# Slot and weight rows of a grouped mixture of experts, spread by four wide products with diagonals

## The edit

Each row is now made by one product of 288 columns: the stationary operand is the all-ones matrix, and the moving one a diagonal matrix for each tile, the identity times the tile's values, which VectorE writes. There are four such products instead of twenty-four. The weights are computed ahead of the slots, right after the choice of experts, and their two products stand ahead of the first gather; the two products of the slots stay behind the transposes. The rows lie in PSUM banks 0 and 2 (slots) and 1 and 3 (weights), and the semaphore `route_ready` counts to 3.

```diff
--- before.py
+++ after.py
@@ -233,6 +233,8 @@
         selT = cut("moe", T)
         slot_row = cut("moe", 2, T)
         wt_row = cut("moe", 2, T)
+        wt_diag = stat[:, :, :]
+        slot_diag = vt.rearrange("p a b -> p (a b)")[:, 0:2 * T].rearrange("p (k t) -> p k t", k=2)
         extra = [hT[:, :, :].rearrange("p a b -> p (a b)")[:, 0:UK * D], big[:, :, :].rearrange("p a b -> p (a b)")[:, 0:UK * D]]
         extra += [cut("moe", UK * D) for _ in range(NEXTRA - 2)]
         assert used["moe"] <= cbt_start
@@ -749,6 +751,9 @@
                 mod_turn(7, kd[:, 1, :]).then_inc(V.mod2_fold, 1)
 
                 pe.wait_ge(V.h2_copied, 5)
+                pe.wait_ge(V.route_ready, 1)
+                for k in range(2):
+                    mm(ps[:, 1 + 2 * k, 0:T], ones, wt_diag[:, k, :], True, True)
 
                 def gather(bank):
                     for t in range(2):
@@ -787,13 +792,10 @@
                 gather(BANK_A).then_inc(V.g0_done, 1)
                 pe.wait_ge(V.x0_copied, 1)
                 transposes(BANK_B, xtok).then_inc(V.g0_done, 1)
-                pe.wait_ge(V.route_ready, 2)
+                pe.wait_ge(V.route_ready, 3)
                 for k in range(2):
-                    for bank, val in ((k, slots), (2 + k, wts)):
-                        for t, (t0, m) in enumerate(TILES):
-                            last = mm(ps[:, bank, t0:t0 + m], val[0:m, k, t:t + 1].to_broadcast([m, P]), ident[0:m, 0:m], True, True)
+                    last = mm(ps[:, 2 * k, 0:T], ones, slot_diag[:, k, :], True, True)
                 last.then_inc(V.g0_done, 1)
-                pe.wait_ge(V.route_ready, 1)
                 pe.sem_inc(mix_over, 1)
                 pe.reg_mov(nn, 0)
 
@@ -1004,7 +1006,7 @@
                 a(xtok, ps[:, BANK_A, 0:GW]).then_inc(V.x0_copied, 1)
                 act.wait_ge(V.g0_done, 2)
                 a(xg, ps[:, BANK_B, 0:GW]).then_inc(V.xg_copied, 1)
-                act.wait_ge(V.route_ready, 1)
+                act.wait_ge(V.route_ready, 2)
                 act.sem_inc(mix_over, 1)
                 nb = act.value_load(nsubi[0:1, E:E + 1], min_val=E, max_val=MAXBLK)
                 with act.Fori(0, nb) as n:
@@ -1374,6 +1376,17 @@
                 v.tensor_copy(mcum[:, 0:E], M[:, 0:E])
                 v.tensor_tensor(mcum[:, E:2 * E], M[:, 0:E], M[:, E:2 * E], ALU.add).then_inc(V.m_ready, 1)
 
+                def spread(diag, val):
+                    v.tensor_tensor(diag[:, :, 0:SEQ].rearrange("p k (t s) -> p k t s", t=2), ident.unsqueeze(1).unsqueeze(1).to_broadcast([P, 2, 2, P]),
+                                    val[:, :, 0:2].unsqueeze(3).to_broadcast([P, 2, 2, P]), ALU.mult)
+                    return v.tensor_tensor(diag[:, :, SEQ:T], bc(ident[:, 0:NS], 2), val[:, :, 2:3].to_broadcast([P, 2, NS]), ALU.mult)
+
+                tt(col(12), col(11), col(2), ALU.add)
+                ch.link(v.reciprocal(col(12), col(12)))
+                v.tensor_tensor(wts[:, 0, :], col(11), col(12), ALU.mult)
+                ch.link(v.tensor_tensor(wts[:, 1, :], col(2), col(12), ALU.mult))
+                spread(wt_diag, wts).then_inc(V.route_ready, 1)
+
                 pos = ps[:, 2, 0:3 * E].rearrange("p (t e) -> p t e", t=3)
                 dve.wait_ge(V.pos_done, 1)
                 ch.link(v.scalar_tensor_tensor(slot0, pos[:, :, 0], 1000.0, r3(10)[:, :, 0], ALU.add, ALU.mult))
@@ -1410,23 +1423,22 @@
                 for k in range(2):
                     last = v.tensor_reduce(slots[:, k, :], r3(3 + 4 * k), AX.X, ALU.add)
                 last.then_inc(V.route_ready, 1)
-                tt(col(12), col(11), col(2), ALU.add)
-                ch.link(v.reciprocal(col(12), col(12)))
-                v.tensor_tensor(wts[:, 0, :], col(11), col(12), ALU.mult)
-                v.tensor_tensor(wts[:, 1, :], col(2), col(12), ALU.mult).then_inc(V.route_ready, 1)
+                dve.wait_ge(V.route_ready, 2)
+                spread(slot_diag, slots).then_inc(V.route_ready, 1)
                 v.tensor_scalar(slots_next[:, :, :], slots[:, :, :], -float(BLK), None, ALU.add)
                 v.tensor_scalar(prow, C("prow"), -float(BLK), None, ALU.add)
                 dve.wait_ge(V.mod2_fold, 3)
                 add_turned(7, 5).then_inc(V.mod2_added, 1)
                 dve.wait_ge(V.mod2_added, 4)
-                dve.wait_ge(V.route_ready, 1)
+                dve.wait_ge(V.route_ready, 2)
                 dve.sem_inc(routed, 1)
                 dve.wait_ge(V.states_stored, 32)
                 v.memset(ysb, 0.0).then_inc(V.y_copied, 1)
                 dve.wait_ge(V.g0_done, 1)
                 dve.wait_ge(V.g0_done, 3)
-                v.tensor_copy(slot_row, ps[:, 0:2, 0:T])
-                ech.link(v.tensor_copy(wt_row, ps[:, 2:4, 0:T]))
+                rows = ps[:, 0:4, 0:T].rearrange("p (k v) t -> p v k t", v=2)
+                v.tensor_copy(slot_row, rows[:, 0])
+                ech.link(v.tensor_copy(wt_row, rows[:, 1]))
                 v.memset(ps[:, 0:SMP_BANK + 1, :], 0.0).then_inc(V.comb_done, 1)
                 dve.sem_inc(mix_over, 1)
```

## The program it belongs to

```python
def grouped_moe(h, w_router, b_router, w_gate, w_up, w_down):
    ...
    probs = jax.nn.softmax(logits, axis=-1)
    ...
    wts, local = lax.top_k(cand, TOP_K)
    wts = wts / jnp.sum(wts, axis=-1, keepdims=True)
    e_idx = g_sel[:, None] * EXPERTS_PER_GROUP + local
    ...
    xs = h_pad[slot_tok].reshape(n_blocks, MOE_BLOCK, D)

    def block_ffn(args):
        xb, e = args
        return (jax.nn.silu(xb @ w_gate[e]) * (xb @ w_up[e])) @ w_down[e]

    ys = lax.map(block_ffn, (xs, block_e)).reshape(cap, D)
    ys = (ys * slot_w[:, None]).astype(h.dtype)
    return jnp.zeros((N + 1, D), h.dtype).at[slot_tok].add(ys)[:N]
```

## Where the time went without the edit

| what | value |
| --- | --- |
| median of 3 runs | 1443.95 us (1441.05 to 1444.44) |
| the profiled execution's own time | 1442.44 us |
| its span in the profile | 1440.6 us |
| mean granted clock of TensorE | 0.919 |
| busy share: PE, DVE, ACT, POOL | 87%, 35%, 18%, 6% |
| DMA over the span | 502.32 MB, 349 GB/s |

### Profiler output for the unedited kernel

The page is one execution under the profiler, slowest core; times in us unless marked ns, Lnnn a source line. Parts: engine busy times, 40 slices in busy tenths (PEclk is TensorE's granted clock), DMA queues, the critical chain, the costliest instruction groups (busy, mean ns, idle before and its releaser), DMA issues.

```text
span 1440.6 us, 34285 instructions
## 1 busy us (share of the span) xinstructions
PE 1253.9 (87%) x14626; PEld 763.3 (53%) x14627; DVE 509.9 (35%) x1286; ACT 257.1 (18%) x485; POOL 92.3 (6%) x142
## 2 busy tenths in 40 slices
PE   6999998977699889989679999898979889999766
PEld 3776655523255456645247766464535445566323
DVE  3597764201112112212037975631202112222013
ACT  2111321100021111211031123211111111121102
POOL 0081010000000000000002610000000000000000
PEclk9999997978899899999789999888979899999778
DMA  9953578999999998999998365779999999999994
GB/s 348 371 228 131 228 253 330 409 409 410 410 410 409 410 361 324 364 410 410 409 402 319 117 223 233 262 310 409 409 410 410 410 410 409 410 361 410 409 410 185
DMA packets 131440, 502.32 MB, mean 349 GB/s; under 512 B 8626, under 2 KB 8946, under 8 KB 131249
## 3 DMA queue, kind: packets, MB, share of 16 engines
q1 hardware_dynamic: 127535, 490.61, 86.1%
q0 software_dynamic: 3456, 10.72, 2.6%
q10 hardware_dynamic: 402, 0.33, 0.1%
HBM read 495.47 MB, written 7.00 MB: 349 GB/s over the span
## 4 chain that ended last, share of the span: by engine, by line
PE 42%; SPq 32%; DMA 20%; issue 3%; DVE 2%; ACT 1%; PEldq 0%; PEld 0%; ACTq 0%; DVEq 0%
PE ps L426 40%; SPq L387 29%; DMA ring<-in_w_exp_down 12%; DMA arena<-in_w_exp_down 5%; DMA ring<-in_w_mod 3%; PE ps L429 2%; SPq L406 1%; SPq L337 1%; ACT arena L877 1%; DVE rt L1332 0%; SPq L390 0%; DVE stat L1066 0%; SPq L386 0%; ACT hT L877 0%; DVE stat L1487 0%
## 5 line engine op out<-in xcount | busy, mean ns | idle before, releaser
L426 PE MATMUL ps<-ring,arena 128*32 128x256 f32 x6720 | 438.3, 411 | 87.0 <-DMA ring<-in_w_exp_up 30.5
L426 PEld LDWEIGHTS ps<-ring,arena 128*32 128x32 f32 x6720 | 219.0, 116 | 278.6 <-DMA ring<-in_w_exp_up 56.4
L426 PE MATMUL ps<-arena 128*32 128x256 f32 (+5 forms) x4188 | 316.9, 398 | 34.7 <-DMA arena<-in_w_exp_down 17.0
L877 ACT ACTIVATE arena<-ps 128x256 f32<-128x256 f32 (+3 forms) x306 | 122.9, 413 | 1078.4 <-PE ps L426 926.9
L426 PE MATMUL ps<-hT,ring 128*128 128x288 f32 x1024 | 255.5, 410 | 3.9 <-ACT hT L877 2.6
L426 PEld LDWEIGHTS ps<-arena 128*32 128x32 f32 (+2 forms) x4188 | 170.1, 133 | 152.3 <-issue 40.9
L426 PEld LDWEIGHTS ps<-hT,ring 128*128 128x128 f32 x1024 | 195.0, 192 | 62.9 <-issue 7.0
L1458 DVE TENSOR_TENSOR arena<-ps,arena 128x256 f32<-128x256 f32 x52 | 22.1, 424 | 454.7 <-ACT arena L877 454.7
L1161 DVE SCALAR_TENSOR_TENSOR arena<-arena,wcT 128x256 f32<-128x256 f32 x240 | 123.5, 576 | 1.6
L1461 DVE TENSOR_TENSOR arena<-ps,arena 128x256 f32<-128x256 f32 x52 | 22.1, 425 | 226.6 <-PE ps L426 226.6
L877 ACT ACT_TABLE_LOAD x66 | 84.7, 1283 | 12.4 <-issue 6.7
(11 more groups left out here) (180 smaller groups left out, 641.4 us busy)
## 6 DMA issues: line engine op xcount, KB each, us to landing
ring<-in_w_exp_gate SPq DMA_DIRECT2D x88, 1024.0 KB, 18.2
ring<-in_w_exp_up SPq DMA_DIRECT2D x88, 1024.0 KB, 18.2
ring<-in_w_exp_down SPq DMA_DIRECT2D x88, 1024.0 KB, 18.3
ring<-in_w_mod SPq DMA_DIRECT2D x48, 1024.0 KB, 9.5
arena<-in_w_exp_down SPq DMA_DIRECT2D x40, 1024.0 KB, 18.6
ring<-in_w_in SPq DMA_DIRECT2D x24, 1024.0 KB, 22.3
arena<-in_w_exp_gate SPq DMA_DIRECT2D x20, 1024.0 KB, 18.3
arena<-in_w_exp_up SPq DMA_DIRECT2D x20, 1024.0 KB, 18.2
```

Source lines behind the costliest of these rows:

```text
L426: return nc.tensor.matmul(out, lhsT, rhs, start=start, stop=stop, skip_group_check=True)
L877: return nc.scalar.activation(out, in_, f, **kw)
```

## Expected

The instant of the first gated weight load was taken to bound the kernel, as weights then stream at 410 GB/s. Row products falling 6.7 - 1.9 = 4.8 us a layer, 9.5 over two: 1443.95 - 9.5 = 1434.5 us, range 1430.5 to 1438.5.

## On the chip

Change in run time: -0.48%.

The changed kernel took 1435.88 us (median of 7 runs, 1430.99 to 1438.52), the kernel before 1442.51 us beside it (7 runs): ratio 0.9952, 95% interval 0.9934 to 0.9969, or 6.9 us faster (4.5 to 9.5). The forecast was 1434.5 us. The profiled execution took 1436.82 us, its span is 1434.8 us and its mean granted clock 0.924.

What follows compares the result with a forecast made beforehand.

Steps and rivals of the forecast that it cites:

- the first expert-weight load: SyncE's load after the end-of-stage handshake in each layer: predicted to go out near 235.0 us instead of 239.78.
- the sum: Chain between routing and first expert, per layer: 6.7 - 1.9 = 4.8 us saved, all counting; 9.5 over two layers.
- the work on the rows: TensorE's products spreading slots and weights: four at about 0.48 us at half clock replace twenty-four, 6.7 us to 1.9.
- its rise: TensorE's granted clock rises at about 239 us; earlier gate products would start at half clock, so TensorE may gain less.
- VectorE's part: Weights and their diagonals, some 1.6 us, fit VectorE's 1.88 us idle before the positions; slots' diagonals, about 0.9, during gather.
- The memset: VectorE's memset, placed in the chain after its two copies and before the end-of-stage handshake; its length was to stay.
- forecast gain of 9.5 us: Whole kernel: 4.8 us saved a layer before the gated load, all of it counting, 9.5 over two layers.
- forecast time of 1434.5 us: Whole kernel: 1443.95 - 9.5 = 1434.5 us; chance 0.92 of being faster by over 0.3%, 0.06 within 0.3%.
- The way to a slower kernel: First gate and up products all at half clock and VectorE delaying routing, over 5 us a layer: 1447 us, chance 0.02.

Runs made afterwards that it cites:

- two variants with later loads: Changed kernel with two further VectorE memsets ahead of the one ending the stage, 1446.39 us; changed kernel with two repeated GpSimd masking products before the stage-open signal, 1445.01 us.

## Afterwards

### Why the prediction was right

**The main cause.** The products that spread the rows stand in the chain that ends in the first expert-weight load which has to wait for the mixer's memory. The change brought that load 5.36 and 4.38 us nearer to the end of the choice of experts in the two layers (14.58 and 15.19 us, in place of 19.94 and 19.57), and the stream of weights, which paces both expert stages at 410 GB/s, began as much earlier: it was 4.9 and 4.5 us ahead. The measured gain was 6.9 us (4.5 to 9.5). When GpSimd's handshake between the end of the mixer and that load was made slower, so that the loads came 10.0 us later while TensorE kept most of its lead, the kernel became 9.5 us slower than the changed one and the gain was gone. What followed the load hardly depended on what came before it: from the second layer's gated load to the landing of the last weights the traces of seven kernels took 469.0 to 469.5 us, and that with an idle pair of products 470.6; from the first layer's gated load to the second layer's copy of the counts all eight took 690.4 to 693.2. The way back is less well shown: that idle pair, added to the kernel before, brought the loads 4.6 us forward in its trace, but the median time changed by only -0.6 us (-2.3 to +1.0).

**The work saved was wide against narrow, not early against late.** With the four wide products all behind the transposes the ratio to the kernel before was 0.9954, with two of them ahead 0.9952; with narrow instructions and the weights' ahead it was 1.0020. Both forms stream the same 2304 columns. But the narrow form has twenty-four instructions, of which six take 1.71 us at half clock, 0.285 us each, whether they stream 128 columns or 32; the load of 128 stationary columns ahead of each takes 0.28 us or more. That fits a pace set by these loads, though no run changed the loads alone. The wide form has eight instructions of 0.52 us each at half clock, longer than such a load. The Trainium skill, "TensorE: Matmul & The Clock Gate", section "LDWEIGHTS (loading the stationary operand)", says that such a load's time goes with the stationary operand's columns and not with its rows; the trace agrees, as tiles of 32 rows cost the same 0.285 us as those of 128.

**Two errors in the sum cancelled, by luck.** The prediction took the work on the rows from 6.7 us to 1.9 at half clock, four products of 0.48, a price from a group of 1024 entries of the profile with 0.25 us each at full clock. That halves a product: the count is of instructions, and a float32 product is two of them here. At half clock a pair of products took 2.08 us, so all four 4.2, and 6.7 - 4.2 = 2.5 us would have been saved, not 4.8. (The twenty-four products that the kernel before was said to have are likewise twelve, in twenty-four instructions; their total came from the timeline and was right.) The rest came from the clock. The prediction kept it at half until about 239 us, and counted its rise only as something TensorE might lose. In the changed kernel it was up by the start of the gather in layer 0 and within the gather in layer 1: gather 1.70 and 2.63 us in place of 3.09, transposes 0.44 in place of 0.69, the pair behind them 1.14 in place of 2.08. In layer 0 that is 1.39 + 0.25 + 0.94 = 2.6 us, which with 2.5 makes 5.1 of the 5.36; in layer 1 it is 0.46 + 0.25 + 0.94 = 1.65, which with 2.5 makes 4.2 of the 4.38.

**The clock by itself.** With the kernel before unchanged but for two wide products that nobody reads, ahead of the gather, the clock rose as early, the twenty-four narrow instructions took 3.80 us in place of 6.69, and the loads came 2.62 and 2.02 us earlier although work had been added. The same page of the Trainium skill, section "Part 1: The HAM clock gate (the "warmup" mystery)", says that "the default state is throttled, and activity releases the throttle". The trace agrees in that the granted clock was at 0.50 in this stretch and at 1.00 soon after the wide pair; but it stayed at 0.50 through the 6.7 us of narrow instructions of the kernel before, in which the profile counts TensorE as busy.

**VectorE's part held.** Its weights and their diagonals were put at 1.6 us, to fit into an idle time of 1.88 us before the positions arrive. They did: idle time fell to 0.47 us, and the read of the positions stands 2.13 us after the copy of the counts that ends the choice of experts, as before (2.14).

**The memset was not in the chain.** The prediction put VectorE's memset of 2.19 us between the rows and the load. VectorE's report went out at 236.4 us, before the memset began; with the report moved ahead of the memset in the program the loads stayed at 19.92 and 19.16 us after that copy (19.94 and 19.57 before). As the memset kept its length, the sum didn't suffer. The pause there is GpSimd's drain of 1.6 to 1.9 us.

**The forecast gain of 9.5 us met the loads (9.7), less so the time (6.9).** Some of the difference can be seen: the stream's lead was 4.9 us in layer 0, as there it ran without a real pause and could not start earlier; it was down to 4.5 us at the issue of that layer's last four loads (412.1 us after the copy of the counts before, 407.6 after); from the first layer's gated load to the second layer's copy the changed kernel took 693.2 us, the kernel before 691.3; and in the profiled execution the final adding took 3.21 us at half clock, not 1.83. What is left stays open. The changed kernel and the six others timed took 1.7 to 5.6 us more than their loads' shift from the kernel before would give, even the one that only moved VectorE's report (1.7 us); the most had the narrow instructions with the weights' ahead, whose loads were read in a short execution (1441.18 us, median 1444.51). Their traces show some of it where no edit acts: from the start to the copy that ends the first choice of experts they took 219.6 to 222.4 us, before 219.8; from the last weights' landing to the end 20.9 to 22.2, before 20.8. With the traced spans in place of the medians the rest is 1.5 to 3.9 us, and the changed kernel has the most. With one trace of the kernel before, chance and cause can't be told apart. Against the changed kernel, its two variants with later loads agree with the shift, within some 3 us: 10.0 us later and 9.5 slower, 11.3 later and 11.4 slower.

**The forecast time of 1434.5 us met the measured 1435.88 in part by luck too.** It was reckoned from a median of 1443.95 us (3 runs), and with 7 runs that is 1442.51, from which the same gain would have given 1433.0.

**The way to a slower kernel** that was named, a late rise of the clock and a late VectorE, took place in neither part.

### What to carry to other kernels

Where small products spread values over partitions, count instructions and loads of the stationary operand, not columns alone: one wide product with a constant stationary operand and a diagonal moving one did in 1.0 us at half clock what six narrow instructions did in 1.7. Before you price TensorE's work in a thin stretch, read the clock there and ask whether the change will move its rise; and take a price per instruction or per product, never one for the other. When weights stream at full rate for hundreds of us, the instant at which the stream restarts is what a stretch before it should be judged by, so follow the handshake to that load through the queues' own rows, semaphore events and drains included.

### What was not expected of the hardware

- Two wide products (2.1 us) ahead of the gather had the clock at full by the gather's start or within it in all eight layers traced of four kernels. Without them it rose that early in only two layers of eight. In one execution of the kernel with all wide products behind the transposes TensorE has the same instructions up to the gather in both layers, and the gather took 2.55 us in one and 3.09 in the other.
- In the kernel before VectorE's semaphore event went out 0.6 us before the memset that stands ahead of it in the program had started (236.4 and 236.98 us).
- Two GpSimd products, 1.89 us each where the mixer has them, took 4.95 us together beside VectorE's memset and selection matrices.
